# Prompt attention: the products with the values taken ahead of turning the joined group

## The chip, the cores and the metric

The kernel runs on one core of one Trainium2 chip. The time is the device time of one execution in microseconds (us). The engines that matter here are TensorE (PE in the profile; PEld is its weight load), VectorE (DVE), ScalarE (ACT), GpSimd (POOL) and SyncE (SP, which issues the DMAs).

## What is computed

One inference step of a two-layer trunk, for 1024 prompt tokens and 8 x 4 sample tokens: layer 0 is a Conformer convolution, layer 1 differential attention. Only the prompt part of the attention is touched here. It has 16 heads in 4 groups; the 4 heads of a group share keys and values. Every head has two score maps (c = 0 and 1), and the second softmax is taken from the first with a weight `lam`:

```python
s = einsum('ntkgch,nskch->nkgcts', q, k) * SCALE
s = where(k_pos[None, :] <= q_pos[:, None], s, -inf)
p = softmax(s, axis=-1)
a = p[:, :, :, 0] - lam * p[:, :, :, 1]
o = einsum('nkgts,nskv->ntkgv', a, v)
```

## The kernel before

All products are made from operands split into a high and a low part, in three matmuls (high by high, high by low, low by high).

In the prompt attention a head is cut into 8 blocks of 128 queries. Since the mask leaves out the later keys, block i needs 128 (i + 1) keys. A step handles one tile of up to 512 keys of one block: blocks 0 to 3 take one step each, blocks 4 to 7 two, so a head has 12 steps (`UNITS`). They are called r = 0 to 11 below; the scores of these steps have 128, 256, 384, 512, 512, 128, 512, 256, 512, 384, 512 and 512 keys. The steps of all heads follow each other without a break, 48 for a group of heads. Every engine has its own hand-written list of what it does in step y, and the lists are tied by semaphores:

- PE, `scores(y)` (lines 1681 and 1687): both score maps of the step, into one of two pairs of score banks. It waits (`exp_done`) until ACT has taken the exponentials of step y - 2 out of the same banks.
- DVE, `maxes(y)` (1858): the largest score of each row; for the second tile of a block also the running one (1862).
- ACT, `exp(y)` (1780): the exponentials of both maps with their sums; `weight` (1785) for the second tile.
- DVE `coefficients`, POOL `join` (1931 to 1938): the two maps become one matrix `p0`, the joined group.
- PE, `turn(y - 6)` (1697; `LAG` is 6): the joined blocks of six steps ago are transposed into one of two banks. It waits for `join` and for DVE's `lo` of two turns ago.
- ACT, `hi(y - 6)` (1796): the high part of the turned blocks goes to `aThi`. DVE, `lo(y - 6)` (1891): the low part goes to `aTlo`.
- PE, `values` (1715): the products of the older head's turned matrix with the values. The table `VALUES` puts them 13 to 21 steps behind the head's first step: in r = 1, 2, 3 for the first half of the older head's queries and in r = 6, 7, 8, 9 for the second. In r = 0, 4, 5, 10, 11 there are none.
- ACT `output` (1803, 1805) and `sums` (1809), PE `total` (1723): the older head's result and its squares.

The lists are carried out in order. ACT's list for step y begins with `hi(y - 6)` and goes on to `exp(y)`; DVE's begins with `maxes(y)` and ends with `lo(y - 6)`. PE's list is the function `step` at lines 1727 to 1738: the scores, the turn, the values, the totals.

Of the kernel before, what the change touches and what calls it, by code (L numbers as in the profile page):

```python
# [134 lines left out]
def build(nc, a, o):  # L135

    ctx = ExitStack()
    with ctx:
        def sem(name):

            return ctx.enter_context(nc.semaphore(name))
# [466 lines left out]
        class OutProj:  # L608
# [3 lines left out]
            y = [sem(f"y_done{s}") for s in range(2)]  # L612
# [957 lines left out]
        def load_keys(sp, b, s, free=None):  # L1570
            for page in range(PAGES):
                n = page_number(sp, b, page)
                if page == 0 and free is not None:
# [10 lines left out]
        VALUES = {13: (0, (0,)), 14: (0, (1, 2)), 15: (0, (3,)),  # L1584
                  18: (1, (0, 1)), 19: (1, (2, 3)), 20: (1, (4, 5)), 21: (1, (6, 7))}
# [9 lines left out]
        def due(y, top, steps):  # L1595

            return [(j, steps[y - UNITS * j]) for j in range(min(y, top - 1) // UNITS + 1) if y - UNITS * j in steps]

        def tile_of(y):

            j, r = divmod(y, UNITS)
            return (QT * j + r, 0) if r < 4 else (QT * j + 4 + (r - 4) // 2, r % 2)
# [5 lines left out]
        def tgroups(x):  # L1608

            j, i = divmod(x, QT)  # L1610
            first = 12 * j + (i if i < 4 else 4 + 2 * (i - 4))
            return [(first + n, 4 * n, min(4, i + 1 - 4 * n)) for n in range(i // 4 + 1)]

        def parts(x):

            return 1 if x % QT < 4 else 2

        def unit_of(x, n):

            return tgroups(x)[n][0]  # L1620
# [5 lines left out]
        def width(x, n):  # L1626
            return min(512, P * (x % QT + 1) - 512 * n)

        def score_ap(x, n, c):
            return ps[:, 2 * (unit_of(x, n) % 2) + c, 0:width(x, n)]  # L1630
# [11 lines left out]
        with nc.Block() as block:  # L1642
# [22 lines left out]
            @block.tensor  # L1665
            def _(pe):
                def scores(g, x, n):
                    j, i = divmod(x, QT)
                    s, w, u = j % 2, width(x, n), unit_of(x, n)
                    if x % NX in (0, 4) and n == x % NX // 4:  # L1670
                        pe.wait_ge(k_ready, 2 * (g + x // NX) + n + 1)
                    if i == 0:
                        pe.wait_ge(qlo_ready, GH * g + j + 1)
                    if u >= 2:
                        pe.wait_ge(exp_done, 2 * NU * g + 2 * (u - 2) + 2)
                    dst = [score_ap(x, n, c) for c in range(2)]
                    masked = n == parts(x) - 1
                    for m, (ql, kr) in enumerate(((qhi, khi), (qhi, klo), (qlo, khi))):
                        for c in range(2):
                            rows_ = slice(HD * c, HD * c + HD)  # L1680
                            mm = pe.matmul(dst[c], ql[s][rows_, i * P:(i + 1) * P], kr[rows_, 512 * n:512 * n + w],  # L1681
                                           start=m == 0, stop=m == 2 and not masked)
                            if m == 2 and not masked:
                                mm.then_inc(s_done, 1)
                    if masked:
                        for c in range(2):
                            pe.matmul(dst[c][:, w - P:w], identb[:, :], causalb[:, :], start=False, stop=True  # L1687
                                      ).then_inc(s_done, 1)

                def turn(g, y):  # L1690
                    x, n = tile_of(y)
                    tg, b0, nb = tgroups(x)[n]
                    pe.wait_ge(comb_done, NX * g + x + 1)
                    if tg >= 2:
                        pe.wait_ge(lo_done, NU * g + tg - 1)
                    for b in range(b0, b0 + nb):
                        mm = pe.transpose(ps[:, 4 + tg % 2, (b - b0) * P:(b - b0 + 1) * P],
                                          p0[x % QT][:, b * P:(b + 1) * P], ident)
                    mm.then_inc(tg_done, 1)

                def values(g, j, half, blocks):

                    nb = 4 + 4 * half
                    if blocks[0] == 0:
                        if half == 0:
                            pe.wait_ge(v_ready, g + j // GH + 1)
                        pe.wait_ge(lo_done, NU * g + UNITS * j + (4 if half == 0 else UNITS - 1))
                        if j >= 1:
                            pe.wait_ge(ssq_done, 2 * (GH * g + j - 1) + half + 1)
                    if half == 1 and blocks[0] == 4:  # L1710
                        pe.wait_ge(lo_done, NU * g + UNITS * j + UNITS)
                    for b in blocks:
                        c0 = max(0, b - 4 * half) * P
                        for n, (v, at_) in enumerate(((vhi, aThi), (vhi, aTlo), (vlo, aThi))):
                            mm = pe.matmul(ps[:, 6 + half, c0:512], v[:, b, :], at_[half][:, b, c0:512],
                                           start=b == 0 and n == 0, stop=b == nb - 1 and n == 2)
                    if blocks[-1] == nb - 1:
                        mm.then_inc(pv_done, 1)

                def total(g, j, half):  # L1720
                    pe.wait_ge(oev, 2 * (GH * g + j) + half + 1)
                    for q in range(4):
                        mm = pe.matmul(ps[:, 6 + half, q:q + 1], osq[:, q * P:(q + 1) * P], ones[:, 0:1],
                                       start=True, stop=True)
                    mm.then_inc(n_done, 1)

                def step(g, y, top):
                    late = y % NU == 0
                    if y < top and not late:
                        scores(g, *tile_of(y))  # L1730
                    if 0 <= y - LAG < top:
                        turn(g, y - LAG)
                    for h, part in due(y, top, VALUES):
                        values(g, h, *part)
                    if y < top and late:
                        scores(g, *tile_of(y))
                    for h, half in due(y, top, TOTALS):
                        total(g, h, half)

                pe.wait_ge(consts_r, 2)  # L1740
                for y in range(PRE):
                    step(0, y, NU)
                with pe.Fori(0, NG - 1) as g:
                    for y in range(PRE, NU + PRE):
                        step(g, y, 2 * NU)
                for y in range(PRE, NU + TAIL):
                    step(NG - 1, y, NU)
# [700 lines left out]
```

## Time and profile before

| | us |
|---|---|
| median of 3 runs | 2236.94 |
| lowest and highest run | 2232.0, 2242.04 |
| the profiled execution | 2232.8 |
| its span, first to last instruction | 2231.0 |
| prompt attention within the span, about | 1328 to 1820 |

Over the whole span PE is busy for 92%, POOL for 57%, DVE for 52%, ACT for 45%. Within the stretch of the prompt attention, 492 us long, the figures are 425.11 us for PE, 394.08 for POOL, 384.70 for ACT and 349.13 for DVE, with a mean granted TensorE clock of 0.87; in the projections just ahead of it (1000 to 1328) the granted clock is 0.99. Engine shares over the span say little about this stage: what matters is which wait ends last in a head of about 27 to 33 us, and that is read from the rows in time order.

### The profile page before, as it was taken

The page shows a single profiled execution, that of the slowest core. Times are in us where ns is not written, and L with a number is a line of the kernel's source. Part 1 is how long each engine was busy: PE and PEld are TensorE (multiplying, and loading weights), DVE is VectorE, ACT ScalarE, POOL GpSimd, SP SyncE. Part 2 cuts the span into 40 slices and gives each one's busy share as a digit, 9 for nine tenths or more (in the row PEclk, how much of TensorE's full clock was granted, in tenths as well). Part 3 has the DMA queues.
Part 4 walks back from the last instruction along what each step waited for, and adds up shares of the span by engine and source line. Part 5 has one row for each costly group of instructions (what it writes and reads, how often), then busy time and mean ns, then how long its engine had stood idle before and what let it go on. Part 6 is the DMA issues. An engine that isn't in the chain of part 4 may idle for free. (4 is left out here: it accounts for less than half of the span.)

```text
span 2231.0 us, 36784 instructions
## 1 busy us (share of the span) xinstructions
PE 2056.9 (92%) x12977; PEld 1888.7 (85%) x12977; DVE 1165.3 (52%) x2122; ACT 998.8 (45%) x2060; POOL 1280.6 (57%) x870
## 2 busy tenths in 40 slices
PE   6999999999979998999999988889888888988998
PEld 6999999999969998999999976666566665668998
DVE  5899999999791004222100017776677753436001
ACT  4566656565462112111221137877787852223111
POOL 3799999999474335444212238777877841225332
PEclk8999999999989999999999998988898989998998
DMA  7111212112343233333432330000100037752321
GB/s 260 56 58 58 66 45 63 58 58 67 101 160 98 65 114 92 102 99 106 131 106 86 105 115 29 30 30 19 39 10 19 1 97 243 246 180 67 88 64 78
DMA packets 183366, 195.75 MB, mean 88 GB/s; under 512 B 12074, under 2 KB 147699, under 8 KB 182611
## 3 DMA queue, kind: packets, MB, share of 16 engines
q1 hardware_dynamic: 183232, 194.12, 28.0%
q8 instruction: 65, 1.06, 0.2%
q14 instruction: 69, 0.57, 0.1%
HBM read 145.46 MB, written 47.63 MB: 87 GB/s over the span
## 5 line engine op out<-in xcount | busy, mean ns | idle before, releaser
L258 PE MATMUL ps<-Hhi,w_hi 128*128 128x352 f32 x2064 | 668.8, 324 | 7.7 <-POOL w_lo L238 7.7
L258 PE MATMUL ps<-Hlo,w_hi 128*128 128x352 f32 x2064 | 662.9, 321 | 0.0
L258 PE MATMUL ps<-Hhi,w_lo 128*128 128x352 f32 x2064 | 662.5, 321 | 0.0
L238 POOL TENSOR_TENSOR w_lo<-w_raw,w_hi 128x1024 fp32r<-128x1024 f32 x116 | 289.0, 2493 | 574.5 <-ACT w_hi L234 574.5
L234 ACT ACTIVATE w_hi<-w_raw 128x1024 fp32r<-128x1024 f32 x116 | 122.7, 1058 | 658.2 <-PE ps L258 387.6
L258 PEld LDWEIGHTS ps<-Hhi,w_hi 128*128 128x128 f32 x2064 | 388.3, 188 | 10.4 <-issue 10.3
L258 PEld LDWEIGHTS ps<-Hlo,w_hi 128*128 128x128 f32 x2064 | 388.9, 188 | 0.0
L258 PEld LDWEIGHTS ps<-Hhi,w_lo 128*128 128x128 f32 x2064 | 387.9, 188 | 0.0
L1006 POOL TENSOR_TENSOR pool_acc<-pool_acc,prod 128x512 f32<-128x512 f32 x224 | 321.7, 1436 | 27.5
L1780 ACT ACTIVATE p<-ps,stats 128x512 f32<-128x512 f32 (+3 forms) x384 | 220.4, 585 | 35.7 <-DVE stats L1862 18.7
L1858 DVE TENSOR_REDUCE stats<-ps 128x1 f32<-128x512 f32 (+3 forms) x384 | 195.2, 550 | 78.8 <-PE ps L1687 54.4
L917 ACT ACTIVATE prod<-u_pairs,dw_pair_sums 128x512 f32<-128x512 f32 x240 | 162.1, 716 | 122.2 <-POOL pool_acc L1006 78.8
L1938 POOL TENSOR_TENSOR p<-p,p 128x128 f32<-128x128 f32 (+7 forms) x128 | 182.2, 1424 | 10.7
L1075 DVE SCALAR_TENSOR_TENSOR ps<-U,dww,ps 128x512 f32<-128x512 f32 (+1 forms) x240 | 178.6, 744 | 0.0
L697 DVE TENSOR_TENSOR Y<-ps,xres 128x1056 f32 x16 | 20.1, 1258 | 292.6 <-PE ps L623 292.4
L623 PE MATMUL ps<-Ghi,w_hi 128*128 128x352 f32 x672 | 148.2, 329 | 24.3 <-DVE Glo L732 9.4
L1085 DVE SCALAR_TENSOR_TENSOR ps<-U,dww,ps 128x512 f32<-128x512 f32 x224 | 167.1, 746 | 1.1
L1681 PE MATMUL ps<-khi,qhi 64*128 64x512 f32 (+3 forms) x384 | 93.4, 483 | 64.4 <-ACT p L1780 50.4
L623 PE MATMUL ps<-Glo,w_hi 128*128 128x352 f32 x672 | 146.8, 327 | 0.0
L623 PE MATMUL ps<-Ghi,w_lo 128*128 128x352 f32 x672 | 146.6, 326 | 0.0
L623 PEld LDWEIGHTS ps<-Ghi,w_hi 128*128 128x128 f32 x672 | 116.4, 192 | 26.4 <-issue 19.9
L1342 DVE TENSOR_TENSOR klo<-kraw,khi 128x512 fp32r<-128x512 f32 x8 | 6.2, 790 | 244.8 <-ACT khi L1337 234.6
(268 smaller groups left out, 3583.1 us busy)
## 6 DMA issues: line engine op xcount, KB each, us to landing
w_raw<-conv_w_in SPq DMA_DIRECT2D x48, 512.0 KB, 3.8
w_raw<-attn_w_in SPq DMA_DIRECT2D x40, 512.0 KB, 4.9
kpage<-cache_k SPq DMA_DIRECT2D x64, 256.0 KB, 3.0
vpage<-cache_v SPq DMA_DIRECT2D x64, 256.0 KB
res<-Y SPq DMA_DIRECT2D x2, 4224.0 KB, 17.5
gate<-sg SPq DMA_DIRECT2D x16, 528.0 KB, 5.2
sgl<-gate SPq DMA_DIRECT2D x16, 528.0 KB, 3.5
xres<-res SPq DMA_DIRECT2D x16, 528.0 KB, 3.8
```

Of the source, the lines that this page charges most:

```text
L234: act.activation(whi[s][:, :, :], raw[s][:, :, :], ACT.Copy).then_inc(w_hi, 1)
L238: pool.tensor_tensor(wlo[s][:, :, :], raw[s][:, :, :], whi[s][:, :, :].bitcast(F32), ALU.subtract).then_inc(w_lo, 1)
L258: mm = pe.matmul(ps[:, 3 * dst + c, 0:CH], w[:, k, :], r(k)[:, c * CH:(c + 1) * CH], start=start and k == 0 and w is whi[s] and r is rhs_h ...
L623: mm = pe.matmul(ps[:, 3 * d + c, 0:CH], w[:, kk % KD, :], r[:, kk, c * CH:(c + 1) * CH], start=(kk == 0 and w is wh and r is Ghi), stop=( ...
L917: act.activation(prod[r % 4][:, :], us[j % 2][:, q:q + HALF], ACT.Copy, scale=dws[:, j, q:q + 1]).then_inc(prod_ready, 1)
L1006: pool.tensor_tensor(pacc[j % 2][:, :], pacc[j % 2][:, :], prod[r % 4][:, :], ALU.add).then_inc(prod_used, 1)
L1075: dve.scalar_tensor_tensor(out=acc[0][:, 0:n], in0=uk, scalar=wk, in1=acc[0][:, 0:n], op0=ALU.mult, op1=ALU.add).then_inc(a_tap, 1)
L1085: dve.scalar_tensor_tensor(out=acc[1], in0=uk, scalar=wk, in1=acc[1], op0=ALU.mult, op1=ALU.add).then_inc(b_tap, 1)
L1681: mm = pe.matmul(dst[c], ql[s][rows_, i * P:(i + 1) * P], kr[rows_, 512 * n:512 * n + w], start=m == 0, stop=m == 2 and not masked)
L1780: act.activation(dst[:, 512 * n:512 * n + width(x, n)], score_ap(x, n, c), ACT.Exp, bias=stat(x, peak), accum_out=stat(x, total)).then_inc ...
L1858: dve.tensor_reduce(stat(x, N_NM + 2 * c + n), score_ap(x, n, c), AX.X, ALU.max, negate=True).then_inc(mx_done, 1)
L1938: pool.tensor_tensor(a[:, 0:w], a[:, 0:w], b[:, 0:w], ALU.add).then_inc(comb_done, 1)
```

## The change

In PE's list for a step, the loop over `values` moves from behind `turn` to ahead of it. Nothing else is changed.

```diff
                     late = y % NU == 0
                     if y < top and not late:
                         scores(g, *tile_of(y))
+                    for h, part in due(y, top, VALUES):
+                        values(g, h, *part)
                     if 0 <= y - LAG < top:
                         turn(g, y - LAG)
-                    for h, part in due(y, top, VALUES):
-                        values(g, h, *part)
                     if y < top and late:
                         scores(g, *tile_of(y))
```

The lists of DVE, ACT, POOL and SP are the same, row by row. On PE the two places that matter most are these. The first is step r = 3 on PE: `p_6` is the joined block that is turned, `aThi`, `aTlo` the older head's turned matrix, `vhi`, `vlo` the values; L1693 and L1695 are the turn's waits.

```order
 L1687 MATMUL ps<-causal_mask,ident_mask 128x128 x2
+L1715 MATMUL ps<-aThi_8811,vhi 128x128
+L1715 MATMUL ps<-aTlo_8813,vhi 128x128
+L1715 MATMUL ps<-aThi_8811,vlo 128x128
 L1693 ISA
 L1695 ISA
 L1697 MATMUL ps<-small,p_6_8829 128x128 x3
-L1715 MATMUL ps<-aThi_8811,vhi 128x128
-L1715 MATMUL ps<-aTlo_8813,vhi 128x128
-L1715 MATMUL ps<-aThi_8811,vlo 128x128
 L1675 REGISTER_ALU
```

The three products with the values now stand between the scores and the turn's waits. The second place is step r = 9 on PE, from the end of its scores to the first scores of r = 10. Before:

```order
L1687 MATMUL ps<-causal_mask,ident_mask 128x128 x2
L1693 REGISTER_ALU
L1695 REGISTER_ALU
L1697 MATMUL ps<-small,p_3_8826 128x128 x4
L1715 MATMUL ps<-aThi_8812,vhi 128x256
L1715 MATMUL ps<-aTlo_8814,vhi 128x256
L1715 MATMUL ps<-aThi_8812,vlo 128x256
L1715 MATMUL ps<-aThi_8812,vhi 128x128
L1715 MATMUL ps<-aTlo_8814,vhi 128x128
L1715 MATMUL ps<-aThi_8812,vlo 128x128
L1675 REGISTER_ALU
L1681 MATMUL ps<-khi,qhi_8806 128x512 x2
```

And the same place on PE in the changed kernel:

```order
L1687 MATMUL ps<-causal_mask,ident_mask 128x128 x2
L1715 MATMUL ps<-aThi_8812,vhi 128x256
L1715 MATMUL ps<-aTlo_8814,vhi 128x256
L1715 MATMUL ps<-aThi_8812,vlo 128x256
L1715 MATMUL ps<-aThi_8812,vhi 128x128
L1715 MATMUL ps<-aTlo_8814,vhi 128x128
L1715 MATMUL ps<-aThi_8812,vlo 128x128
L1693 REGISTER_ALU
L1695 REGISTER_ALU
L1697 MATMUL ps<-small,p_3_8826 128x128 x4
L1675 REGISTER_ALU
L1681 MATMUL ps<-khi,qhi_8806 128x512 x2
```

Six products have moved ahead of the turn; the scores of the next step follow the turn directly. Steps without values (r = 0, 4, 5, 10, 11) are as before.

## Rows read from the trace of the kernel before

**Rows 1.** Windows: us; busy PE, PEld, DVE, ACT, POOL; clock; DMA.

```profile
1328.00:1820.00 492.00, 425.11 (x2780) 316.16 (x2781) 349.13 (x1110) 384.70 (x1207) 394.08 (x403) 0.87 0.08 27
```

**Rows 2.** Waits from 1328 to 1820: who for whom, us, times, longest.

```profile
ACT aThi L1796 <- PE ps L1697: 71.3, 68, 2.8
...
PE ps L1681 <- ACT p L1780: 50.4, 56, 2.2
...
PE ps L1697 <- DVE aTlo L1891: 4.3, 5, 1.0
```

**Rows 3.** Windows, each from the scores of r = 1 to those of the next head.

```profile
1352.79:1382.82 30.03, 25.24 (x168) 17.88 (x168) 23.20 (x69) 23.64 (x75) 26.44 (x27) 0.89 0.17 54
...
1506.90:1538.01 31.11, 27.84 (x176) 21.08 (x176) 21.29 (x69) 23.70 (x76) 24.13 (x26) 0.83 0.06 17
...
1757.38:1784.16 26.78, 23.55 (x176) 17.53 (x176) 20.98 (x69) 23.48 (x76) 23.81 (x26) 1.00 0.01 2
```

**Rows 4.** Timeline of PE, r = 2 to 5: start, us, instruction, idle before.

```profile
1760.70 0.61 PE L1697 MATMUL ps<-small,p 128*128 128x128 f32 x4
1761.07 0.42 PE L1715 MATMUL ps<-aThi,vhi 128*128 128x384 f32 x1
...
1762.12 0.50 PE L1681 MATMUL ps<-khi,qhi 64*128 64x512 f32 x2
...
1763.38 0.31 PE L1715 MATMUL ps<-aThi,vhi 128*128 128x128 f32 x1
...
1763.84 0.50 PE L1681 MATMUL ps<-khi,qhi 64*128 64x512 f32 x2
...
1765.54 0.33 PE L1681 MATMUL ps<-khi,qhi 64*128 64x128 f32 x2 [0.16 <-ACT p L1780]
```

**Rows 5.** Timeline of ACT in the same steps.

```profile
1761.44 0.59 ACT L1796 ACTIVATE aThi<-ps 128x512 fp32r<-128x512 f32 x1
...
1762.94 0.22 ACT L1780 ACTIVATION_READ_ACCUMULATOR p<-ps,stats 128x1 f32 x1
...
1763.66 0.49 ACT L1796 ACTIVATE aThi<-ps 128x384 fp32r<-128x384 f32 x1 [0.44 <-PE ps L1697]
```

**Rows 6.** Timeline of ACT at half clock, r = 3.

```profile
1517.46 0.49 ACT L1796 ACTIVATE aThi<-ps 128x384 fp32r<-128x384 f32 x1 [1.75 <-PE ps L1697]
```

**Rows 7.** Timeline of PE at full clock, r = 8 to 0.

```profile
1774.31 0.48 PE L1715 MATMUL ps<-aThi,vhi 128*128 128x512 f32 x1
...
1775.71 0.44 PE L1681 MATMUL ps<-khi,qhi 64*128 64x384 f32 x2
...
1776.56 0.61 PE L1697 MATMUL ps<-small,p 128*128 128x128 f32 x4
1776.92 0.36 PE L1715 MATMUL ps<-aThi,vhi 128*128 128x256 f32 x1
...
1777.73 0.50 PE L1681 MATMUL ps<-khi,qhi 64*128 64x512 f32 x2
...
1779.24 0.50 PE L1681 MATMUL ps<-khi,qhi 64*128 64x512 f32 x2
...
1781.52 0.33 PE L1681 MATMUL ps<-khi,qhi 64*128 64x128 f32 x2 [0.99 <-ACT p L1780]
...
1784.16 0.39 PE L1681 MATMUL ps<-khi,qhi 64*128 64x256 f32 x2 [1.43 <-ACT p L1780]
```

**Rows 8.** Timeline of ACT, r = 8 to 10.

```profile
1774.59 0.49 ACT L1796 ACTIVATE aThi<-ps 128x384 fp32r<-128x384 f32 x1 [0.74 <-PE ps L1697]
...
1776.21 0.21 ACT L1780 ACTIVATION_READ_ACCUMULATOR p<-ps,stats 128x1 f32 x1
...
1777.20 0.60 ACT L1796 ACTIVATE aThi<-ps 128x512 fp32r<-128x512 f32 x1 [0.72 <-PE ps L1697]
1777.95 0.58 ACT L1780 ACTIVATE p<-ps,stats 128x384 f32<-128x384 f32 x1 [0.15 <-DVE stats L1862]
...
1778.99 0.20 ACT L1780 ACTIVATION_READ_ACCUMULATOR p<-ps,stats 128x1 f32 x1
```

## The prediction

> **What bounds the kernel now.** I read the windows first, then the waits of the stage, then one head in time order, PE and ACT side by side. In the stage of the prompt attention PE is busy for 425.11 of 492 us, ACT for 384.70, POOL for 394.08 [rows 1]: none is full. The waits say who stops whom [rows 2]: PE's scores wait for ACT's exponentials, 50.4 us in 56 pieces, and ACT's `hi` waits for PE's turn, 71.3 us in 68 pieces. PE itself hardly waits at the turn: 4.3 us in 5 pieces for DVE's low part.
>
> By heads there are two kinds [rows 3]. Of the 14 stretches from one head's r = 1 to the next one's, ten run at a mean granted clock of 0.89 or less, such as the one of 31.11 us at 0.83; the last runs at full clock and takes 26.78 us. At full clock ACT is busy for 23.48 us of these and PE for 23.55, so ACT is nearly as loaded as PE, and the place of its waits decides.
>
> In that full-clock head the bound changes hands. In steps with values PE is full and ACT waits for it: `hi` of r = 8 waits 0.74 us for the turn, `hi` of r = 9 0.72 us [rows 8]. From r = 9 on ACT's chain is the bound: the exponentials of r = 9 start at 1777.95 and end at 1778.99 + 0.20 = 1779.19, and the scores of r = 11 start at 1779.24, right behind them [rows 7, 8]; then the scores of r = 0 wait 0.99 us and those of r = 1 wait 1.43 us for ACT [rows 7]. The same holds on a smaller scale at r = 3 to 5: `hi` of r = 3 waits 0.44 us for the turn [rows 5], and the scores of r = 5 wait 0.16 us for the exponentials of r = 3 [rows 4].
>
> **The change part by part.** No instruction is added or removed, and no DMA. PE's work in a step keeps its sum, so the step's last PE instruction ends when it did. What moves is the end of the turn: it comes later by the time of the step's values. Behind the turn stands ACT's `hi(y - 6)`, and queued behind that on ACT is `exp(y)`, for which the scores of y + 2 wait. DVE's `lo(y - 6)` waits for `hi`, and behind it stands `maxes(y + 1)`. The values gain the same time, but nobody waits for them: ACT's `output` comes one step later or more in its list, behind exponentials.
>
> Steps r = 1, 6, 7: the turn comes 0.8 to 1.5 us later. The scores that wait for these exponentials are those of r = 3, 8 and 9, and in steps with values PE is full, more than a step behind ACT. I count nothing; the cover is PE's own work of the steps between.
>
> Step r = 2: values last from 1761.07 to 1762.12, 1.05 us; the turn, which ended at 1760.70 + 0.61 = 1761.31, ends at 1762.36 [rows 4]. `hi` started at 1761.44 [rows 5], so it starts 0.92 us later, and its exponentials end at 1762.94 + 0.22 + 0.92 = 1764.08, where PE wants to start the scores of r = 4 at 1763.84 [rows 4]: a new wait of about 0.3 us. It adds nothing of its own, since the next one contains it.
>
> Step r = 3: values last from 1763.38 to 1763.84, 0.46 us [rows 4]. `hi` of r = 3 was waiting for the turn [rows 5], so it starts 0.46 us later, and so do its exponentials and the scores of r = 5, which already wait for them. ACT is the bound from there to r = 6. At half clock it is the same: `hi` of r = 3 waits there 1.75 us for the turn [rows 6], and the longer values of r = 2 end well ahead of it. **Term A: 0.46 us a head.**
>
> Step r = 8: values last from 1774.31 to 1775.71, 1.40 us [rows 7]. `hi` was waiting for the turn [rows 8], so its exponentials end 1.40 us later: 1776.21 + 0.21 + 1.40 = 1777.82, against 1777.73 for the scores of r = 10 [rows 7]; a wait of about 0.1 us, contained in the next term.
>
> Step r = 9: values last from 1776.92 to 1777.73, 0.81 us [rows 7]. `hi` was waiting for the turn and starts 0.81 us later. Its exponentials did not start right behind it: `hi` of this size frees ACT after 0.48 us, at 1777.68, and they waited until 1777.95 for DVE's running maximum [rows 8], which hides 0.26 us. The rest, 0.55 us, moves the exponentials of r = 9, the scores of r = 11 right behind them, and all that hangs on ACT's chain through r = 0 and r = 1. **Term B: 0.55 us a head.**
>
> Between A and B PE is full, so the terms add: 1.01 us a head. Of the 16 heads the first has no older head, and the last one's values fall into steps without scores; so 15 heads pay. 15 x 1.01 = **15.2 us**. On the profiled execution's own time of 2232.8 us that makes 2248.0; the median of the runs is 4.1 us above it, about what one more head at half clock costs (31.11 - 26.78 = 4.33 us [rows 3]), and on the median it makes 2252.1. Bounds of the sum: below, neither delay reaches the end, 0; above, nothing of r = 9 is hidden and the wait at r = 10 comes on top, (0.46 + 0.81 + 0.1) x 15 = 20.6 us. I take 15.2, because both places have a row that shows ACT waiting for exactly this turn and a row that shows PE waiting for exactly these exponentials.
>
> **The rivals.**
>
> *TensorE is the bound, and the order is free.* For it: PE is busy for 86% of the stage [rows 1], and no work is added. Against it: the waits of PE for ACT [rows 2]. It would give 2236.9. This row is the place where a page bears on it: PE's weight loads are busy for only 316.16 of 492 us, 64% [rows 1]. The Trainium skill, "Perfetto Trace Analysis", section "Identifying the Most-Contended Engine", says that matmul busy time is no good measure of how full TensorE is, and to go by the weight loads and the share of peak. By the 86% the sum would be near 0; by that page there is room on PE, and what the change does to the waits decides. The rows of waits agree with the page. What is left of this rival is a part: one of the delays is taken up by waits that I do not see, and 7 to 8 us remain.
>
> *The clock falls in more heads.* The stretch at half clock follows the idle pieces ahead of r = 0 and r = 1, 0.99 and 1.43 us [rows 7]. The change adds idle time of some 0.4 us ahead of r = 11 and 0.3 us at r = 4. If the four heads that now run mostly at full clock lose it too, that costs 4 x 4.33 = 17.3 us more: 2269.4. For it: more idle time on PE, close to where the clock falls now. Against it: the two longest pieces stay as they are.
>
> *The clock falls in fewer heads.* A head becomes about 1 us longer, so the falls, which do not hit every head, meet the idle pieces at other points. Each head that keeps the full clock gives back 4.33 us, so from four heads on the change would be a gain (15.2 / 4.33 = 3.5). With six: 2252.1 - 26.0 = 2226.1, faster than before. For it: the heads differ in this already. Against it: the idle pieces that come ahead of the fall do not shrink.
>
> *The turn's own waits are now hidden.* That is what the new order could win: values run while the turn waits for DVE. The whole of that wait is 4.3 us in 5 pieces [rows 2], and steps without values hold part of it; at most 2232.6.
>
> **How the numbers follow.** A measurement of this kernel can tell about 0.5%, 11.2 us, from no change: slower begins at 2248.1, faster at 2225.7. Forecast, both delays and about as many heads at half clock (2246 to 2258): 0.55. More heads at half clock (2258 to 2270): 0.20. Order free or only part of the delays (2237 to 2246): 0.18. Fewer heads at half clock (2224 to 2237): 0.05. The turn's waits hidden: 0.02. The range leaves out the fewer-heads case, most of the free order and the end of the more-heads case: 2241 to 2267. Slower by over 0.5%: most of the forecast (0.48) and the more-heads case (0.20), 0.68; faster: 0.04; within: 0.28.
>
> **What would show it.** In the profile after: `hi` of r = 8 and r = 9 starts behind the last of the step's values, and ACT waits more for the turn than 71.3 us; the scores of r = 11 and of r = 5 wait about 0.4 to 0.6 us for exponentials; a full-clock head takes 27.8 us in place of 26.78, one at half clock 32.1 in place of 31.11. It would be wrong if the heads keep their lengths, if `hi` of r = 9 does not start later, or if the count of heads at half clock moves by more than two.

## The result, and the profile after

The change makes the kernel slower: 2264.53 us, median of 4 runs (2260.49 to 2267.7), against 2234.47 (4 runs, 2231.28 to 2242.04). The ratio is 1.0127, 95% interval 1.0104 to 1.015. The direction was forecast, and the time lies inside the range of 2241 to 2267, though near its upper end; the loss is 30.1 us where the sum said 15.2. The profiled execution took 2267.7 us, its span is 2265.9.

The waits of the stage after, 1328 to 1860 us (who waits for whom: us in total, times, longest), to be held against [rows 2]:

```profile
ACT aThi L1796 <- PE ps L1697: 120.1, 96, 3.9
...
PE ps L1681 <- ACT p L1780: 64.8, 76, 4.8
...
PE ps L1697 <- DVE aTlo L1891: 4.6, 6, 0.9
```

ACT's waits for the turn rose from 71.3 us to 120.1, and PE's waits for the exponentials from 50.4 us to 64.8. The turn's own wait for DVE did not go away (4.3, now 4.6). Note the longest wait of the scores: it was 2.2 us and is 4.8.

Windows of after (us, then busy time of PE, PEld, DVE, ACT, POOL, granted clock, DMA share, GB/s), three heads from r = 1 to the next r = 1, as in [rows 3]:

```profile
1484.02:1523.45 39.43, 30.50 (x176) 22.50 (x176) 23.02 (x69) 23.84 (x76) 25.78 (x27) 0.78 0.13 42
...
1656.02:1683.83 27.81, 24.06 (x176) 17.64 (x176) 21.18 (x69) 23.55 (x76) 24.18 (x26) 1.00 0.06 19
...
1779.92:1811.28 31.36, 27.64 (x176) 20.74 (x176) 21.10 (x69) 23.44 (x76) 23.91 (x26) 0.87 0.01 1
```

Second row: a head at full clock takes 27.81 us, 1.03 more than the 26.78 of [rows 3], where 1.01 was forecast. Third row: a head at half clock takes 31.36, only 0.25 more than 31.11, where 1.01 was forecast. First row: one of two heads of a kind that was not forecast, 39.43 us; the same head took 33.14 before.

The two places of the terms A and B, in the full-clock head: PE in time order (start, us, instruction, idle time before it and what ended that), r = 3, 5, 9, 11, 0 and 1:

```profile
1661.85 0.30 PE L1715 MATMUL ps<-aThi,vhi 128*128 128x128 f32 x1
...
1662.22 0.51 PE L1697 MATMUL ps<-small,p 128*128 128x128 f32 x3
...
1664.65 0.33 PE L1681 MATMUL ps<-khi,qhi 64*128 64x128 f32 x2 [0.35 <-ACT p L1780]
...
1675.74 0.36 PE L1715 MATMUL ps<-aThi,vhi 128*128 128x256 f32 x1
...
1676.46 0.62 PE L1697 MATMUL ps<-small,p 128*128 128x128 f32 x4
...
1678.89 0.50 PE L1681 MATMUL ps<-khi,qhi 64*128 64x512 f32 x2 [0.34 <-ACT p L1780]
...
1681.08 0.33 PE L1681 MATMUL ps<-khi,qhi 64*128 64x128 f32 x2 [0.90 <-ACT p L1780]
...
1683.83 0.38 PE L1681 MATMUL ps<-khi,qhi 64*128 64x256 f32 x2 [1.54 <-ACT p L1780]
```

And ACT there, the last exponentials of r = 2, `hi` of r = 8, then `hi` and the exponentials of r = 9:

```profile
1662.49 0.21 ACT L1780 ACTIVATION_READ_ACCUMULATOR p<-ps,stats 128x1 f32 x1
...
1675.03 0.49 ACT L1796 ACTIVATE aThi<-ps 128x384 fp32r<-128x384 f32 x1 [1.76 <-PE ps L1697]
...
1677.12 0.60 ACT L1796 ACTIVATE aThi<-ps 128x512 fp32r<-128x512 f32 x1 [0.20 <-PE ps L1697]
1677.61 0.58 ACT L1780 ACTIVATE p<-ps,stats 128x384 f32<-128x384 f32 x1
...
1678.63 0.21 ACT L1780 ACTIVATION_READ_ACCUMULATOR p<-ps,stats 128x1 f32 x1
```

The turn now starts behind the values (1662.22 behind 1661.85, 1676.46 behind 1675.74). The scores of r = 5 wait 0.35 us (0.16 in [rows 4]). The scores of r = 11, which followed without a wait in [rows 7], start at 1678.89, right behind the exponentials of r = 9 (1678.63 + 0.21 = 1678.84), after 0.34 us of idle time. The exponentials of r = 9 follow `hi` without DVE's wait of [rows 8]: that is the hidden 0.26 us of Term B. No wait shows ahead of r = 4 or r = 10. The one forecast at r = 4 is there all the same: its scores start at 1662.75, 0.05 us behind the exponentials of r = 2 (1662.49 + 0.21 = 1662.70), as closely as those of r = 11 follow theirs, and the modelled end of the turn (1662.22 + 0.51 = 1662.73) covers the wait. So the scores of r = 5 come 0.47 us later, counted from r = 1 (1664.65 - 1656.02 = 8.63 us; 1765.54 - 1757.38 = 8.16 before), though the idle time shown ahead of them grew by 0.19 only.

What was not forecast is r = 5 of two heads. PE there, with the turn of r = 3 ahead of the first:

```profile
1495.66 0.52 PE L1697 MATMUL ps<-small,p 128*128 128x128 f32 x3
...
1502.52 0.47 PE L1681 MATMUL ps<-khi,qhi 64*128 64x128 f32 x2 [4.84 <-ACT p L1780]
...
1634.62 0.47 PE L1681 MATMUL ps<-khi,qhi 64*128 64x128 f32 x2 [3.73 <-ACT p L1780]
```

What ACT did ahead of the first of them, from the `sums` of r = 2 to the last exponentials of r = 3:

```profile
1495.96 0.18 ACT L1809 ACTIVATE ssq<-ps 128x4 f32 x1
1497.48 0.49 ACT L1796 ACTIVATE aThi<-ps 128x384 fp32r<-128x384 f32 x1 [1.34 <-issue]
1498.86 0.69 ACT L1780 ACTIVATE p<-ps,stats 128x512 f32<-128x512 f32 x1 [0.88 <-DVE stats L1858]
1501.51 0.20 ACT L1780 ACTIVATION_READ_ACCUMULATOR p<-ps,stats 128x1 f32 x1 [1.97 <-issue]
...
1502.27 0.19 ACT L1780 ACTIVATION_READ_ACCUMULATOR p<-ps,stats 128x1 f32 x1
```

"issue" is time in which ACT waited for nothing that the profile shows. The 0.88 us in between are a wait for DVE's largest scores, and DVE was late too:

```profile
1498.05 1.29 DVE L1858 TENSOR_REDUCE stats<-ps 128x1 f32<-128x512 f32 x2 [2.37 <-PE ps L1681]
```

PE is named as what DVE waited for, but the scores that it takes, those of r = 3, were complete at 1495.49 (1495.20 + 0.29). Both heads (5 and 9, counted from 0) are the second of their group, and r = 3 is where the loop over groups (lines 1837, 1743 and 1910) ends and jumps back on ACT, PE and DVE: a body runs from step `PRE` = 15 to step 62, and step 15 of a group is r = 3 of its second head. The same rows in the kernel before:

```profile
1483.60 0.18 ACT L1809 ACTIVATE ssq<-ps 128x4 f32 x1
1486.04 0.49 ACT L1796 ACTIVATE aThi<-ps 128x384 fp32r<-128x384 f32 x1 [2.27 <-PE ps L1697]
...
1488.02 0.19 ACT L1780 ACTIVATION_READ_ACCUMULATOR p<-ps,stats 128x1 f32 x1
```

There ACT had to wait 2.27 us for the turn of r = 3 in any case, and most of what the jump needed lay within that wait. From the start of `sums` to that of the last accumulator it was 4.42 us before and 6.31 after.

### The profile page after: what moved, and what is told of

Read it like the earlier page. It is cut to its first block and busy times, and to the rows that moved or that the text cites. A ratio compares the mean times of both kernels' runs of the same rounds, so it can differ in the third digit from the quotient of the medians.

```text
span 2265.9 us, 36796 instructions
## 1 busy us (share of the span) xinstructions
PE 2071.0 (91%) x12977; PEld 1894.4 (84%) x12977; DVE 1165.9 (51%) x2122; ACT 996.7 (44%) x2060; POOL 1281.5 (57%) x870
## 5 line engine op out<-in xcount | busy, mean ns | idle before, releaser
L258 PEld LDWEIGHTS ps<-Hhi,w_hi 128*128 128x128 f32 x2064 | 388.3, 188 | 10.2 <-issue 10.1
L1681 PE MATMUL ps<-khi,qhi 64*128 64x512 f32 (+3 forms) x384 | 92.5, 478 | 78.2 <-ACT p L1780 64.8
L1891 DVE TENSOR_TENSOR aTlo<-ps,aThi 128x512 fp32r<-128x512 f32 (+1 forms) x192 | 106.1, 553 | 87.3 <-ACT aThi L1796 87.0
L1796 ACT ACTIVATE aThi<-ps 128x512 fp32r<-128x512 f32 (+1 forms) x192 | 95.8, 499 | 122.9 <-PE ps L1697 120.1
```

The source lines that it names most:

```text
L258: mm = pe.matmul(ps[:, 3 * dst + c, 0:CH], w[:, k, :], r(k)[:, c * CH:(c + 1) * CH], start=start and k == 0 and w is whi[s] and r is rhs_h ...
L1891: dve.tensor_tensor(aTlo[half][:, b0:b0 + nb, cs], ps[:, 4 + tg % 2, 0:nb * P].rearrange("p (b n) -> p b n", b=nb), aThi[half][:, b0:b0 + ...
```

## The experiments

The table gives all kernels. The medians and ratios are from timed runs, each against the kernel before on the same chip (2231.9 to 2234.5 us). The other columns are worked out from one profile each, from the starts of the scores of r = 1 and r = 7 in PE's timeline: the sum of r = 1 to r = 7 for the 11 heads that are not the second of a group, how much of that time ran at half clock by the granted clock in the trace, how many of these heads took over 15.6 us (at full clock all through it is 11.5 to 13.1), the same sum for heads 5 and 9, which hold the jump, and the sum of the 14 stretches from r = 7 to the next head's r = 1. One profile is one execution, and executions of one kernel differ: the seven of early go from 2235.7 us at a mean granted clock of 0.952 to 2253.57 at 0.941. So a count of heads holds for the execution shown and not for the kernel.

| kernel | median us | ratio, 95% | 11 heads, r 1-7 | of it at half clock | over 15.6 | heads 5, 9 | r 7-1 |
|---|---|---|---|---|---|---|---|
| before | 2234.47 | 1 | 164.6 | 58.8 | 6 | 37.7 | 208.5 |
| after | 2264.53 | 1.0127 (1.0104 to 1.015) | 171.5 | 62.5 | 8 | 48.7 | 215.8 |
| early | 2248.25 | 1.0058 (1.003 to 1.0085) | 158.6 | 35.0 | 3 | 48.7 | 208.5 |
| late | 2238.09 | 1.0029 (1.0012 to 1.0047) | 157.5 | 41.7 | 5 | 38.1 | 215.8 |
| free | 2235.5 | 1.0007 (0.9994 to 1.002) | 162.3 | 50.9 | 5 | 38.5 | 209.0 |
| unroll_after | 2255.26 | 1.0102 (1.0083 to 1.0122) | 172.4 | 64.3 | 8 | 36.9 | 215.6 |
| unroll_before | 2225.14 | 0.9956 (0.994 to 0.9972) | 154.9 | 36.8 | 3 | 35.9 | 208.4 |
| jump8 | 2261.1 | 1.0155 (1.0111 to 1.02) | 177.2 | 74.7 | 9 | 36.9 | 218.4 |
| spread | 2214.92 | 0.9913 (0.9891 to 0.9936) | 142.5 | 33.1 | 0 | 39.4 | 208.6 |
| spread_after | 2233.67 | 0.9992 (0.9977 to 1.0007) | 143.2 | 32.6 | 1 | 44.5 | 215.7 |
| spread_unroll | 2210.25 | 0.9914 (0.9884 to 0.9944) | 140.2 | 26.7 | 0 | 35.7 | 208.5 |

The first two of the profile's columns go together. With the length that r = 1 to 7 has in full-clock heads (12.58 us before, 13.04 after, 12.99 in early, 12.63 in late), the sum is 11 such lengths and 0.45 us more for each us at half clock, in all four: 138.4 + 0.45 x 58.8 = 164.9 before, for example, where 164.6 was measured. This is an estimate from these profiles; it is used below.

**The parts apart: early, late, free.** The values go ahead of the turn in some steps only. Against the changed kernel:

```diff
-                    for h, part in due(y, top, VALUES):
-                        values(g, h, *part)
+                    ahead = y % UNITS in (1, 2, 3)
+                    if ahead:
+                        for h, part in due(y, top, VALUES):
+                            values(g, h, *part)
                     if 0 <= y - LAG < top:
                         turn(g, y - LAG)
+                    if not ahead:
+                        for h, part in due(y, top, VALUES):
+                            values(g, h, *part)
```

The set is (1, 2, 3) in early, (6, 7, 8, 9) in late and (1, 6, 7) in free.

> Only the steps r = 1, 2, 3 take the values ahead of the turn; the others are as before. Theory (two delays): term A alone, 15 x 0.46 = 6.9 us on 2234.5, so 2241; if the long waits of ACT at r = 3 of two heads (5.2 and 4.3 us where 2.0 is usual in the changed kernel) belong to this part, 3 to 8 us more, 2244 to 2249. Rival (every moved step costs its values' time): 15 x (0.8 + 1.05 + 0.46) = 35 us, 2269. Rival (the clock alone made the difference): no delay at r = 5, and a time that depends on the count of heads at half clock alone.

> Only the steps r = 6, 7, 8, 9 take the values ahead of the turn. Theory: term B alone, 15 x 0.55 = 8.3 us, so 2243, with a wait of about 0.3 us ahead of the scores of r = 11 and none of the long waits at r = 3. Rival (every moved step costs): 15 x 5.3 = 80 us at most, far above. Rival (clock): up to 17 us more, if heads that ran at full clock lose it.

> Only the steps r = 1, 6, 7 take the values ahead of the turn, the steps that the prediction counted at nothing. Theory: 0, 2234 within 5 us. Rival (every moved step costs): 15 x (0.8 + 1.5 + 1.5) = 57 us at most; a third of that, 19 us, would already disprove the counting.

Measured: +14.5 us, +4.3 us and +1.8 us by the medians (before: 2233.75). The last head of [rows 3], the one that ran at full clock before, does so in early and in late too. Its windows, early first:

```profile
1766.39:1793.64 27.25, 23.84 (x177) 17.54 (x178) 20.86 (x69) 23.61 (x76) 23.81 (x26) 1.00 0.00 2
```

and late:

```profile
1759.97:1787.32 27.35, 23.81 (x177) 17.68 (x177) 21.09 (x69) 23.36 (x76) 23.88 (x26) 1.00 0.01 1
```

Against 26.78 that is 0.47 us for the early part alone and 0.57 for the late part alone: Terms A (0.46) and B (0.55), each by itself. Free can't be told from before (its interval holds 1), so r = 1, 6 and 7 cost next to nothing, as forecast. In late the r 7-1 column grows by 7.3 us, the same as in after, and in early not at all: in these kernels that column is Term B. Late as a whole costs only 4.3 us where 8.3 were expected; in its profile the 11 heads spend 17.1 us less at half clock than before. But early costs 14.5 us where Term A makes 6.9 (0.46 x 15). Its heads 5 and 9 tell why: 48.7 us against 37.7, the two long waits at r = 5. So these belong to the early part, and the late part has none. Early and late together are the whole change (free holds steps of both), and they add up to 18.8 us, not 30.1. The missing 11.3 us go with the clock: over all timed runs the mean granted clock of an execution is 0.945 for before, 0.946 in early, 0.949 in late and 0.942 in after. Why it is lowest with both parts together, no run here shows.

**The loop written out: unroll_after and unroll_before.** The loop over groups becomes straight code on PE, ACT, DVE and POOL, in the changed kernel and in the kernel before:

```diff
-                with act.Fori(0, NG - 1) as g:
+                for g in range(NG - 1):
                     for y in range(PRE, NU + PRE):
```

> The changed kernel with the loop over the groups of heads written out on TensorE, ScalarE, VectorE and GpSimd; the work and its order are the same. Theory (the waits of 5.2 and 4.3 us at r = 3 of two heads come with the jump back at the loop's end, which lies just there): these two waits are gone, the two heads are as long as the others of their kind (33 us in place of 39), and 3 to 10 us are won: 2255 to 2261. Rival (the waits come from the transfer of queries and values in flight there): they stay, 2264.

> The kernel before with the same loop written out. Theory (in the kernel before the jump back lies in time that ScalarE spends waiting for the turn, which hides it): 0 to -5 us, 2229 to 2234, against -9 us in the changed kernel, so the changed kernel stays some 21 to 26 us behind without any loop. Rival (the jump costs both kernels alike): -9 us here too, 2225.

The place of the jump on ACT in unroll_after, `sums` to the last accumulator as above:

```profile
1491.78 0.18 ACT L1809 ACTIVATE ssq<-ps 128x4 f32<-128x4 f32 x1
1492.04 0.49 ACT L1796 ACTIVATE aThi<-ps 128x384 fp32r<-128x384 f32 x1
...
1493.66 0.21 ACT L1780 ACTIVATION_READ_ACCUMULATOR p<-ps,stats 128x1 f32 x1
```

and PE's scores of r = 5 behind it:

```profile
1493.92 0.33 PE L1681 MATMUL ps<-khi,qhi 64*128 64x128 f32 x2 [0.42 <-ACT p L1780]
```

The 6.31 us are 1.88, and the wait of 4.84 us is 0.42. Heads 5 and 9 go from 48.7 to 36.9: that the loop makes these waits is shown. All four engines were written out at once, so the parts of ACT's own jump and of DVE's were not separated; in unroll_after DVE's largest scores of r = 3 follow its `lo` at once, at 1491.41. In unroll_before, ACT's `hi` at the same place:

```profile
1486.64 0.49 ACT L1796 ACTIVATE aThi<-ps 128x384 fp32r<-128x384 f32 x1 [2.26 <-PE ps L1697]
```

With no jump there ACT waits as long for the turn (2.26 us, 2.27 with the jump): in the kernel before the jump was hidden behind that wait. From `sums` to the last accumulator it takes 4.06 us there (1484.20 to 1488.26) against 4.42 with the jump, so 0.36 us of the jump did show before, against 4.43 (6.31 - 1.88) after. The DMA packets of instruction code point to the reason for the "issue" time. The queue's row (packets, MB, share of 16 engines) in the stretch from 1494 to 1503 of after:

```profile
q14 instruction: 5, 0.04, 1.2%
```

the same from 1481 to 1490 of before:

```profile
q14 instruction: 5, 0.04, 1.4%
```

and the queues' rows from 1489 to 1498 of unroll_after:

```profile
q8 instruction: 1, 0.02, 0.8%
q14 instruction: 1, 0.01, 0.3%
```

The Trainium skill, "Runtime: NRT & Kernel Launch", section "Instruction fetch mechanics", says: "A taken branch whose target isn't in the current 2-page window forces a DMA fetch of the target page before execution can continue — an ifetch stall." The rows agree in kind: five packets of code where the loop jumps, in both kernels, and two where it doesn't. That the engines waited for these packets is not shown. The page gives no length for the stall; here ACT's stretch is 4.4 us longer, of which 0.88 is the wait for DVE.

By the medians, though, writing the loop out gains 9.3 us in the changed kernel (8.6 when each is held against before on its own chip) and 8.4 us in the kernel before, where I had expected at most 5: the rival's number, 2225, is what was measured. The change costs 30.1 us without the loop too (2255.26 - 2225.14). The rival's reason does not fit the profile: in unroll_before, heads 5 and 9 give only 1.8 of the gain, and the 11 ordinary heads, which hold no jump, give 9.7, with 22.0 us less at half clock (0.45 x 22.0 = 9.9). The ten timed runs agree, with a mean granted clock of 0.948 against 0.944 for before on that chip. Why the clock stays up longer without the loop is open. So the jump's 11 us are not simply on top of the other terms.

**The jump at another step: jump8.** In the changed kernel the loop's end moves from r = 3 to r = 8:

```diff
-        PRE = max(SUMS) - UNITS + 1
+        PRE = max(SUMS) - UNITS + 6
```

> The changed kernel with the loop's end five steps later, at r = 8 in place of r = 3; the work and its order are the same. There ScalarE waits about 1.8 us for the turn in every head. Theory (ScalarE and VectorE lose time at the jump back, and the place of the jump decides how much of it shows): r = 1 to 7 of the two heads falls from 24.7 and 24.0 to about 18.5 us, r = 7 to 1 of the heads with the jump grows by 0 to 3 us each, and 5 to 12 us are won, 2253 to 2260. Rival (the long waits belong to what the two heads do at r = 3 and not to the jump): they stay, 2264.

The long waits at r = 5 are gone (heads 5 and 9: 36.9 us, as in unroll_after). The jump now shows at r = 10 and r = 11 of these heads; PE there:

```profile
1506.89 0.50 PE L1681 MATMUL ps<-khi,qhi 64*128 64x512 f32 x2 [0.29 <-ACT p L1780]
...
1509.47 0.50 PE L1681 MATMUL ps<-khi,qhi 64*128 64x512 f32 x2 [1.03 <-ACT p L1780]
```

So at this place it costs about 1.0 us (0.29 + 1.03 - 0.34), not 5: what shows depends on what ACT would have waited for anyway. But the median is no better by more than the noise: 3.4 us below after, 0.8 when each is held against before on its own chip (2231.88 and 2234.47), and the ratios overlap; 5 to 12 were expected. In the profile the 11 ordinary heads spend 12.2 us more at half clock, and their sum grows by 5.7 us; the mean granted clock of the runs is 0.940, against 0.942 in after. So part of what was saved at the jump went to the clock; the rest is not accounted for.

**The idle time filled: spread, spread_after, spread_unroll.** In spread, for every head but the first of a group, the older head's first half of the values moves from r = 1, 2, 3 to the older head's own r = 11 and the next r = 0 and 1, just where PE waits; the order of turn and values is that of before:

```diff
+        EARLIER = {11: (0, (0,)), 12: (0, (1, 2)), 13: (0, (3,)),
+                   18: (1, (0, 1)), 19: (1, (2, 3)), 20: (1, (4, 5)), 21: (1, (6, 7))}
...
+            def table(j):
+                return EARLIER if steps is VALUES and j % GH else steps
```

Spread_after is the same with the values ahead of the turn, spread_unroll is spread with the loop written out.

> The kernel before, with the first half's values of heads 1, 2 and 3 of each group moved from r = 1, 2, 3 of the next head to r = 11 of their own head and r = 0 and 1 of the next, behind the turn. Theory (half clock follows the idle pieces ahead of the scores of r = 0 and r = 1, and costs about 4 us a head in r = 1 to 7): values of 0.8 and 1.05 us fill pieces of 0.99 and 1.43 us, these heads keep the full clock, and r = 1 to 7 takes at most 12.6 us: 7 or 8 heads less at half clock, some 30 us won, 2195 to 2215. Rival (half clock has another cause): the same count of heads at half clock, and less than 10 us won.

> The same table of values in the changed kernel: the values ahead of the turn in each step. Theory: half clock goes here too, so what is left against the run with the same table and the turn first is term B, 11 to 15 heads of 0.5 us, some 6 to 8 us, and the long waits at the loop's end, 5 us each if they stay exposed: 6 to 18 us above that run. Rival (the two orders differ by the clock alone): the same time as that run within 3 us.

> The kernel before with the values of the first half moved into the idle pieces, and the loop written out. Theory: the two heads with the jump lose what they have above the others of their kind in r = 1 to 7 (18.8 and 20.6 us against 17.2), some 5 us: 2207 to 2212. Rival (the 8 us of the written-out loop on the kernel before come from the jump itself): 2206 or less.

A head of spread, from r = 1 to the next r = 1:

```profile
1500.32:1526.63 26.31, 23.71 (x176) 17.31 (x176) 21.19 (x69) 23.33 (x76) 24.18 (x26) 1.00 0.06 21
```

and PE's scores at r = 0 and r = 1 at its end:

```profile
1523.85 0.33 PE L1686 MATMUL ps<-khi,qhi 64*128 64x128 f32 x2 [0.20 <-ACT p L1785]
...
1526.63 0.39 PE L1686 MATMUL ps<-khi,qhi 64*128 64x256 f32 x2 [0.70 <-ACT p L1785]
```

The idle pieces are 0.20 and 0.70 us in place of the 0.99 and 1.43 of [rows 7], and this head keeps full clock. Spread beats the kernel before by 0.9%, 18.6 us on the same chip where some 30 were expected, and the changed one by more; with the loop written out it is 2210.25 us. That none of the 11 ordinary heads is over 15.6 us does not mean that half clock is gone. With values moved out of r = 1 to 3 that stretch is shorter, 12.0 us at full clock in place of 12.6, and six of the 11 heads still have a part of it at half clock, 33.1 us in all against 58.8 before. The longest, r = 1 to 7 of a group's first head:

```profile
1555.29:1570.47 15.18, 14.32 (x79) 10.35 (x79) 10.49 (x33) 12.30 (x40) 12.35 (x13) 0.69 0.11 35
```

So of the 22 us that these heads save, about 6 are the shorter stretch (11 x 0.58), and the rest goes with the clock. With half clock cut to the same extent in both (33.1 and 32.6 us), the change of this study still costs 18.75 us by the medians (spread_after against spread), just over the 6 to 18 expected. Their two profiles are 24.1 us apart: 7.1 in r 7-1 (Term B), 5.1 in heads 5 and 9 (the jump again), 3.0 in heads 1 and 13, 0.8 in the ordinary heads (whose values of r = 1 to 3 are moved away, so that Term A has no place there), and 8.1 ahead of head 1 and behind r = 7 of the last.

## Why the prediction was right, and where it failed

**The range.** The measured 2264.53 lies in it, in the part (2258 to 2267) that I gave to more heads at half clock. That case did not come about: by the count that I used, stretches at a mean granted clock of 0.89 or less, 11 of 14 run so after, against ten. That the range reached so far was luck; the time got there by other ways, told below.

**Steps that count nothing (r = 1, 6, 7).** Held: free is at 1.0007, and its full-clock r = 1 to 7 takes 12.7 us where before took 12.6.

**Terms A and B at full clock.** Held in mechanism and size. A: 0.46 forecast, 0.47 in early's head. B: 0.55 forecast, 0.57 in late's head and 7.3 / 14 = 0.52 a head over all heads of after. The waits of 0.4 to 0.6 us that were to show it came out at 0.35 and 0.34, since part of the delay lies ahead of r = 4. The rival that the order is free falls with this, and so does the one that the turn's waits get hidden (4.3 and 4.6 us).

**"At half clock it is the same."** The delay held, the length of the head did not. Term A is there at half clock too, when heads with as much half clock are compared, r = 1 to 7, without the values of r = 2 and 3 ahead of the turn and with them. Before and early:

```profile
1633.34:1650.14 16.80, 15.98 (x88) 12.32 (x88) 9.87 (x32) 11.95 (x39) 13.66 (x14) 0.72 0.10 32
```

```profile
1513.34:1530.55 17.21, 16.16 (x90) 12.21 (x90) 9.98 (x32) 11.78 (x39) 13.66 (x14) 0.73 0.10 31
```

Late and after:

```profile
1694.99:1711.58 16.59, 15.77 (x88) 12.25 (x88) 10.48 (x33) 12.28 (x39) 12.75 (x13) 0.73 0.10 32
```

```profile
1714.00:1731.08 17.08, 16.02 (x88) 12.18 (x88) 10.38 (x33) 12.23 (x39) 12.78 (x13) 0.73 0.10 31
```

The differences are 0.41 and 0.49 us. What I had wrong is that a head keeps its half clock: 32.1 us were forecast for a head, and 31.36 measured. In r = 1 to 7 the third and fourth heads of a group that ran at half clock took 16.7 to 16.9 us before, and one 15.7; after, it is 16.1 to 16.6. The reason is the place of the half-clock stretch. Windows of after around the start and the end of it (clock in the third last column), the head with r = 1 at 1779.92:

```profile
1777.60:1778.00 0.40, 0.40 (x8) 0.31 (x5) 0.40 (x1) 0.40 (x3) 0.40 (x1) 0.62 0.00 0
1778.00:1787.50 9.50, 8.64 (x41) 7.16 (x39) 4.70 (x21) 5.54 (x19) 8.29 (x10) 0.50 0.00 1
1788.00:1789.00 1.00, 1.00 (x10) 0.64 (x8) 0.00 (x0) 0.56 (x2) 0.92 (x3) 1.00 0.00 0
```

and of before, the head with r = 1 at 1506.90:

```profile
1505.00:1506.00 1.00, 0.33 (x3) 0.09 (x1) 0.96 (x5) 0.81 (x4) 0.92 (x2) 1.00 0.00 0
1507.00:1516.00 9.00, 9.00 (x41) 7.72 (x43) 4.43 (x17) 5.53 (x19) 7.82 (x10) 0.50 0.00 1
1517.00:1518.00 1.00, 1.00 (x12) 0.89 (x12) 0.93 (x2) 0.54 (x2) 1.00 (x1) 1.00 0.00 0
```

In after the clock falls about 2.2 us ahead of r = 1, in r = 0, and is back before r = 3; in before it falls between 1506 and 1507, less than 1 us ahead of r = 1, and is back only between 1516 and 1517, in r = 3. An earlier fall lies more in PE's idle time (the stretch from r = 7 to r = 1 that holds it is no longer than the others, 14.7 us), so these heads lose less in r = 1 to 7, and that offsets Term A. Why the clock falls earlier there is not shown.

**The sum (15.2 us).** This is where the forecast failed. Going by the two profiles, after is 34.9 us longer (2265.9 - 2231.0; the profiled execution of after is the slowest of its four): 11.0 in r = 1 to 7 of heads 5 and 9, 6.9 in the 11 ordinary heads, 3.3 in heads 1 and 13, 7.3 in r 7-1, 4.3 behind r = 7 of the last head and 2.2 ahead of head 1. Of the ordinary heads' 6.9, Term A makes 5.1 (11 x 0.46).

- The term that was missing: the loop's jump. I followed `hi` and the exponentials of r = 3 in a head without a jump and multiplied by 15. In two of the 15 heads ACT's list holds something between `sums` and `hi` that is no row in the timeline, and the wait that covered it (2.27 us for the turn) was there only as long as the turn came late against ACT. With the values of r = 2 ahead of the turn, ACT reaches the jump later, PE's turn of r = 3 has ended by then (1495.66 + 0.52 = 1496.18, and `hi` starts at 1497.48), and the cover is gone. Beyond Term A this makes 10.1 us (11.0 - 2 x 0.46). A part of it is clock: at each of the long waits PE falls to half clock a second time in the head. The first of them:

```profile
1501.50:1507.50 6.00, 4.98 (x21) 3.55 (x22) 3.28 (x9) 5.31 (x17) 2.04 (x2) 0.50 0.00 1
```

- The clock in the other heads, priced at nothing in the sum: small in these profiles. The 11 ordinary heads spend 62.5 us of r = 1 to 7 at half clock, against 58.8, which makes 1.7 us (0.45 x 3.7); heads 1 and 13 lose 2.4 us beyond Term A, with 4.0 us more at half clock.
- The last head's values, counted at nothing: they run partly at half clock in both kernels, but not the same ones. Twelve products of 512 columns in a row take 5.28 us in after (1850.23 to the next instruction at 1855.51), at half clock, and 2.89 before (1819.11 to 1822.00), at full clock: 2.4 of the 4.3 us. Whether that comes from the change is not shown.
- The 2.2 us ahead of head 1 lie where no order was changed: over all eleven profiles head 1's r = 1 starts between 1351.06 and 1355.61, and the lowest is jump8, in which the values stand ahead of the turn as well.

**What stays open.** Which heads lose the clock differs from kernel to kernel in a way that no run here explains: early has three over 15.6 us though it adds idle time, and behind the idle pieces of [rows 7] the next head stayed at full clock (12.60 us from r = 1 to 7). So some 10 us of the total cannot be given to a single part of the change, and early and late do not add up to after. Why the jump needs 1.34 + 1.97 us of "issue" time on ACT in after, and little more than the 2.27 us that it hid behind in before, was not separated.

## What to carry to other kernels

Work that is moved ahead of an instruction is paid for on the engine that waits for that instruction: follow what is queued behind it there, up to the next point where somebody waits (0.8 us of products on PE became 0.55 us a head by way of ACT's list). Mark in the timeline where each engine's loop jumps back, and what wait hides it, before multiplying a price by the number of heads. And look for work that fits into the idle pieces ahead of a stall: filling those around r = 0 and r = 1 gave 0.9%, more than any order of turn and values that ran here.

## What the hardware showed that was not expected

- At a loop's jump back ACT took up to 4.4 us more than in straight code (6.31 against 1.88 us): two pieces of its own, ahead of `hi` (1.34) and in the middle of the exponentials (1.97), and 0.88 us of waiting for DVE, which jumps too. PE's wait behind it was 4.84 and 3.73 us, or about 1.0 us more with the jump at another step; where ACT waited anyway, 0.36 us of it showed on ACT.
- PE fell to half clock behind short idle pieces: 0.90 and 1.57 us ahead of r = 0 and r = 1 of the head with r = 1 at 1506.90, which took 31.1 us in place of 26.8. Pieces of 0.99 and 1.43 us [rows 7] were followed by full clock in another head, so their length alone does not decide it.
- Each us of r = 1 to 7 at half clock cost about 0.45 us, an estimate from the sums of four profiles; where PE is the only limit it would be 0.5.
